# A hybrid decoder block on eight cores: norm pipeline shared by two engines, weight tiles reordered, compression operands stored by step

### What does this kernel compute?

```python
h = rms_norm(x, norm_w[0])                # x: (1, 2048, 1024)
proj = h @ w_in                           # columns: DeltaNet | Conformer | NSA
o_dn = gated_deltanet(...)                # causal convolution of 4 taps, silu, chunked delta rule
o_cf = conformer_conv(...)                # value * sigmoid(gate), 31 taps, layer norm over channels, silu
o_nsa = nsa_mixer(...)                    # compressed, selected and windowed attention
x = x + rms_norm(concat(o_dn, o_cf, o_nsa) @ w_out, norm_w[1])
x = x + rms_norm((silu(h2 @ w_gate) * (h2 @ w_up)) @ w_down, norm_w[3])   # h2 = rms_norm(x, norm_w[2])

# inside nsa_mixer: 127 blocks of 32 tokens, one every 16 tokens, for keys and for values
win_idx = np.arange(127)[:, None] * 16 + np.arange(32)[None, :]
blocks = (kv_heads(t)[:, :, win_idx] + pos).reshape(1, 2, 127, 32 * 64)
compressed = silu(blocks @ w1) @ w2
```

### What does the change do?

1. The norm of odd tiles is done by VectorE alone, in one `scalar_tensor_tensor` (times reciprocal root, times `wb`); GpSimd multiplies the even tiles only. VectorE waits for `wb` once, ahead of all.
2. A fourth bank for transposes: `acc[4]`. The eight early pieces use the other four `acc` banks.
3. In `ROWS` the conformer's tiles no longer stand together: T_DK+1 stands behind the first pair, T_DK+2 behind the second. The `between` entries move with them.
4. ScalarE stores the rows T_KC and T_VC by place in the stride: token 16n+j goes to column 128j+n. The bank is read with a step of 16 columns, the row is written in runs. `pairs` holds 8 steps of 128 columns for two parities instead of all tokens twice, and the moving operand of L783 is a run of 127 adjacent columns.

```diff
@@ -116,10 +116,11 @@
+STRIDED = T_KC, T_VC
...
-    T_SM, T_DK, T_CF, T_CF + 1, T_CF + 2, T_CF + 3, T_DK + 1, T_DZ, T_DK + 2, T_DZ + 1, T_DV, T_DZ + 2, T_DV + 1, T_DQ,
+    T_SM, T_DK, T_CF, T_CF + 1, T_DK + 1, T_CF + 2, T_CF + 3, T_DK + 2, T_DZ, T_DZ + 1, T_DV, T_DZ + 2, T_DV + 1, T_DQ,
...
-        XT, TURNED = 5, 3
+        XT, TURNED, FIRST = 5, 4, 4
...
-        turned = [cf_bank, *sm_banks]
+        turned = [cf_bank, *sm_banks, acc[FIRST]]
...
+        def bank_of(n):
+
+            return acc[n % FIRST if n < EARLY * TB else (n - EARLY * TB) % ACC]
...
-            for t in range(NT):
+            for t in range(0, NT, 2):
                 pool.wait_ge(squared, t + 1)
                 pool.tensor_tensor(xt[:, t % XT, :], xt[:, t % XT, :], wb[:, :], ALU.mult).then_inc(weighted, 1)
-                if 2 <= t < 2 + EARLY:
-                    low(t - 2)
+                if 2 <= t < 2 + 2 * EARLY:
+                    low(t // 2 - 1)
...
+                bank = bank_of(n)[:, 0:ROWS[r][1][c][1]]
+                if ROWS[r][0] in STRIDED:
+                    bank = bank.rearrange("p (n j) -> p j n", j=CMP_STRIDE)
...
-            between = {3: softplus, 9: decays, 10: cf_squares, 12: cf_root, 14: cf_out}
+            between = {2: softplus, 7: decays, 9: cf_squares, 11: cf_root, 13: cf_out}
...
-                dve.wait_ge(weighted, t + 1)
-                dve.tensor_scalar(xt[:, t % XT, :], xt[:, t % XT, :], rstd[:, t:t + 1], None, ALU.mult).then_inc(normed, 1)
-
+                if t % 2 == 0:
+                    dve.wait_ge(weighted, t // 2 + 1)
+                    dve.tensor_scalar(xt[:, t % XT, :], xt[:, t % XT, :], rstd[:, t:t + 1], None, ALU.mult).then_inc(normed, 1)
+                else:
+                    dve.scalar_tensor_tensor(xt[:, t % XT, :], xt[:, t % XT, :], rstd[:, t:t + 1], wb[:, :],
+                                             ALU.mult, ALU.mult).then_inc(normed, 1)
...
-            between = {2: small_by_token, 3: log_decay, 7: summed_decay, 11: decay_rows, 10: cf_center, 13: cf_scale}
+            between = {1: small_by_token, 2: log_decay, 5: summed_decay, 8: decay_rows, 9: cf_center, 12: cf_scale}
...
-            between = {2: turn_small, 7: sum_decays, 10: turn_decays, 9: cf_mean, 12: cf_variance}
+            between = {2: turn_small, 5: sum_decays, 8: turn_decays, 9: cf_mean, 11: cf_variance}
...
-        self.pairs = {(x, g): sb(f"pairs_{x}{g}", [P, SEQ]) for x in "kv" for g in range(2)}
+        self.pairs = {(x, g): sb(f"pairs_{x}{g}", [P, CMP_STRIDE // 2, P]) for x in "kv" for g in range(2)}
...
-                sp.dma_start(self.pairs[x, g][0:DH, :], self.proj[t][at, :]).then_inc(self.loaded[x], 16)
-                sp.dma_start(self.pairs[x, g][DH:P, 0:SEQ - 1], self.proj[t][at, 1:SEQ]).then_inc(self.loaded[x], 16)
+                by_step = self.proj[t][at, :].rearrange("d (l r n) -> d r l n", r=2, n=P)
+                for r in range(2):
+                    sp.dma_start(self.pairs[x, g][r * DH:(r + 1) * DH, :, :], by_step[:, r]).then_inc(self.loaded[x], 16)
...
-                                     self.pairs[x, g][:, 2 * l:2 * l + CMP_STRIDE * (N_CMP - 1) + 1:CMP_STRIDE],
+                                     self.pairs[x, g][:, l % (steps // 2), l // (steps // 2):l // (steps // 2) + N_CMP],
```

More of the change, by code:

```diff
@@ L200, in nth, with emptied @@
             return EARLY * c + r if r < EARLY else pieces_to[r] - len(ROWS[r][1]) + c
+        def bank_of(n):
+            return acc[n % FIRST if n < EARLY * TB else (n - EARLY * TB) % ACC]
+        def emptied(eng, n):
+            if n < EARLY * TB + FIRST:
+                wait(eng, taken, n - FIRST + 1)
+            else:
+                eng.wait_ge(taken, n - ACC + 1)
         def part(t, g):
@@ L300, in take_piece @@
                 act.wait_ge(summed, n + 1)
-                act.activation(dst, acc[n % ACC][:, 0:ROWS[r][1][c][1]], func).then_inc(taken, 1)
+                bank = bank_of(n)[:, 0:ROWS[r][1][c][1]]
+                if ROWS[r][0] in STRIDED:
+                    bank = bank.rearrange("p (n j) -> p j n", j=CMP_STRIDE)
+                act.activation(dst, bank, func).then_inc(taken, 1)
             def take(r, dst, func=ACT.Copy):
@@ L319, in take_long @@
                         act.wait_ge(row_sent[f % 2], 16 * len([t for t in longs[f % 2:f:2] if t in KEYS_VALUES]))
-                take(r, lambda at, size: row[:, f % 2, PAD + at:PAD + at + size])
+                whole = row[:, f % 2, PAD:PAD + SEQ]
+                if tile in STRIDED:
+                    by_place = whole.rearrange("p (j n) -> p j n", j=CMP_STRIDE)
+                    take(r, lambda at, size: by_place[:, :, at // CMP_STRIDE:(at + size) // CMP_STRIDE])
+                else:
+                    take(r, lambda at, size: whole[:, at:at + size])
                 if tile in KEYS_VALUES:
@@ L535, in norm @@
                 dve.wait_ge(inverted, t + 1)
-                dve.wait_ge(weighted, t + 1)
-                dve.tensor_scalar(xt[:, t % XT, :], xt[:, t % XT, :], rstd[:, t:t + 1], None, ALU.mult).then_inc(normed, 1)
+                if t % 2 == 0:
+                    dve.wait_ge(weighted, t // 2 + 1)
+                    dve.tensor_scalar(xt[:, t % XT, :], xt[:, t % XT, :], rstd[:, t:t + 1], None, ALU.mult).then_inc(normed, 1)
+                else:
+                    dve.scalar_tensor_tensor(xt[:, t % XT, :], xt[:, t % XT, :], rstd[:, t:t + 1], wb[:, :],
+                                             ALU.mult, ALU.mult).then_inc(normed, 1)
+            dve.wait_ge(wb_in, 16)
             for t in range(2):
@@ L607, in product @@
                 n = nth(r, c)
-                if k == 0 and n >= ACC:
-                    pe.wait_ge(taken, n - ACC + 1)
-                bank = acc[n % ACC][:, 0:size]
+                if k == 0:
+                    emptied(pe, n)
+                bank = bank_of(n)[:, 0:size]
                 weights, h = w_hi[:, r % SPLIT, k * P:(k + 1) * P], (h_hi[:, k, at:at + size], h_lo[:, k, at:at + size])
```

### What did one profiled run look like?

One profiled execution on the slowest core, in us unless ns is written; L12 is line 12 of the kernel. 1 busy time (PEld: TensorE's weight loads), 2 busy tenths in 40 slices (PEclk: granted clock), 3 DMA queues, 4 the chain that ended last, 5 costly groups with the idle time before them and its releaser, 6 DMA issues. The chain is left out here.

```text
span 1130.8 us, 15431 instructions; the slowest of 8 cores (1113.7 to 1130.8 us)
## 1 busy us (share of the span) xinstructions
PE 942.3 (83%) x6106; PEld 794.2 (70%) x6106; DVE 564.5 (50%) x1140; ACT 405.4 (36%) x659; POOL 260.6 (23%) x144
## 2 busy tenths in 40 slices
PE   2886999999997257846889987998999469999997
PEld 1675888888886156624667865776888359999996
DVE  3636976561000125677397369568333446443432
ACT  5645233332211112513334342452443344433432
POOL 6643212221112001401101112120001013344341
PEclk9998999999999578877787886797799689999998
DMA  6422123223221994534533532620410667444521
GB/s 216 124 76 93 57 81 102 93 79 117 84 74 75 199 224 80 148 100 80 154 116 60 144 95 74 134 70 15 85 36 15 204 256 253 179 183 170 203 75 38
DMA packets 100583, 131.79 MB, mean 117 GB/s; under 512 B 55776, under 2 KB 75424, under 8 KB 95776
## 3 DMA queue, kind: packets, MB, share of 16 engines
q1 hardware_dynamic: 97488, 118.35, 36.6%
q10 hardware_dynamic: 3024, 12.45, 2.8%
HBM read 106.70 MB, written 24.08 MB: 116 GB/s over the span
## 5 line engine op out<-in xcount | busy, mean ns | idle before, releaser
L70 PE MATMUL proj_acc<-layer_h_hi,proj_w_hi 128*128 128x512 f32 (+2 forms) x456 | 168.8, 370 | 10.6 <-POOL proj_w_lo L264 10.6
L71 PE MATMUL proj_acc<-layer_h_lo,proj_w_hi 128*128 128x512 f32 (+2 forms) x456 | 167.3, 367 | 0.0
L72 PE MATMUL proj_acc<-layer_h_hi,proj_w_lo 128*128 128x512 f32 (+2 forms) x456 | 167.1, 366 | 0.0
L264 POOL TENSOR_TENSOR proj_w_lo<-proj_w_raw,proj_w_hi 128x1024 fp32r<-128x1024 f32 x25 | 64.9, 2596 | 214.6 <-ACT proj_w_hi L282 214.5
L70 PE MATMUL out_bank<-out_h_hi,out_gu_hi 128*128 128x256 f32 x352 | 100.5, 285 | 3.7 <-POOL out_gu_lo L2100 3.7
L70 PEld LDWEIGHTS proj_acc<-layer_h_hi,proj_w_hi 128*128 128x128 f32 x456 | 86.4, 190 | 24.0 <-POOL proj_w_lo L264 10.8
L71 PE MATMUL out_bank<-out_h_lo,out_gu_hi 128*128 128x256 f32 x352 | 100.4, 285 | 0.0
L72 PE MATMUL out_bank<-out_h_hi,out_gu_lo 128*128 128x256 f32 x352 | 100.3, 285 | 0.0
L2095 POOL TENSOR_TENSOR out_w_lo<-out_w_raw,out_w_hi 128x1024 fp32r<-128x1024 f32 x22 | 73.8, 3360 | 110.6 <-ACT out_w_hi L2171 110.6
L72 PEld LDWEIGHTS proj_acc<-layer_h_hi,proj_w_lo 128*128 128x128 f32 x456 | 86.4, 189 | 13.5
L71 PEld LDWEIGHTS proj_acc<-layer_h_lo,proj_w_hi 128*128 128x128 f32 x456 | 86.5, 190 | 13.1
(11 more groups left out here) (289 smaller groups left out, 1917.0 us busy)
## 6 DMA issues: line engine op xcount, KB each, us to landing
out_gu_raw<-in_w_gate_up SPq DMA_DIRECT2D x22, 1024.0 KB, 6.4
proj_w_raw<-in_w_in SPq DMA_DIRECT2D x26, 512.0 KB, 3.5
form_bc<-rows SPq DMA_DIRECT2D x16, 768.0 KB, 6.4
out_w_raw<-in_w_down SPq DMA_DIRECT2D x22, 512.0 KB, 3.4
turn_xt<-in_x SPq DMA_DIRECT2D x16, 512.0 KB, 4.2
proj<-proj_work ACTq DMA_DIRECT2D x6, 1024.0 KB, 3.9
form_kv<-proj SPq DMA_DIRECT2D x16, 384.0 KB, 5.2
at<-form_bc SPq DMA_DIRECT2D x16, 384.0 KB, 3.1
```

The source lines that it names most:

```text
L70: pe.matmul(out, w_hi, a_hi, start=start, stop=False)
L71: pe.matmul(out, w_hi, a_lo, start=False, stop=False)
L72: return pe.matmul(out, w_lo, a_hi, start=False, stop=stop)
L264: pool.tensor_tensor(w_lo[:, r % SPLIT, :], w_raw[:, r % RAW, :], w_hi[:, r % SPLIT, :].bitcast(F32), ALU.subtract).then_inc(lo_done, 1)
```

### How long did it take before?

| what | value |
|---|---|
| time, median of 3 runs (lowest, highest) | 1133.46 us (1127.49, 1136.88) |
| the profiled execution's own time | 1132.56 us |
| its span on the slowest core (core 4) | 1130.8 us |
| spans of the 8 cores | 1113.7 to 1130.8 us |
| PE busy | 942.3 us (83%) |
| DVE, ACT, POOL busy | 564.5, 405.4, 260.6 us |
| DMA | 131.79 MB, mean 117 GB/s |

### Did it help?

The kernel now needs 1.6% less time.

The changed kernel takes 0.984 of the time of before, with an interval of 0.981 to 0.987: 1115 us where before is 1133.46. On another chip, beside some of the experiments, the same kernel gave 0.984 again (0.979 to 0.988).

A forecast was written before the change was run, and what follows sets the result against it. TensorE was taken to bound the kernel, with time won only where it waits or its work gets cheaper. The terms summed as 1132.6 - 2.7 + 1.4 - 14.4 = 1116.9, taken as 1117 us, range 1106 to 1127.

The forecast's parts named there:

- Compression, the transfers: Second stage, loads of `pairs`: 2.1 MB less at 211 GB/s, so v lands 10 us earlier and k 5 us.
- Compression, the products: L783's passes on adjacent columns: 0.111 us at full clock, 0.22 at half; v part 9.7 us instead of 14.04.
- Rows: First stage: the `w_lo` wait goes, 13.4 us with half clock; about 12 us arises at `cf_mean`; net 1.4 us slower.
- the half clock behind the wait: TensorE behind the new wait at `cf_mean`: the same 2.8 us of half clock as behind the old wait, 15 together.
- Filling: Start of the first stage: the last `h_lo` of tile 3 at about 30.6 against 33.27, first product 2.7 us earlier.
- the norms of tiles 4 and 5 cost about 5 us with one collision each: VectorE in the filling: these norms stand ahead of the last `h_lo` and take about 5 us, slowed by GpSimd.
- The sum: Whole kernel: 2.7 us won in filling, 1.4 lost in rows, 14.4 won in compression, giving 1116.9 us.
- Slow small loads, or products that don't speed up: Rival in the compression: it gives 9 us instead of 14.4, so 1122 us; chance 0.15.
- No new wait at `cf_mean`: Rival in the first stage's rows: VectorE is in time, 15 us more are won, 1102 us; chance 0.06.
- The gain is taken up later: Rival behind the compression: a chain that doesn't pass it takes half the gain, 1124 us; chance 0.18.
- Slower by 512-byte runs: Rival in the loads of `pairs`: 4096 small packets make v land later; at 60 GB/s 1142 us; chance 0.05.

The follow-up runs named there:

- doubled loads: The changed kernel with each of the 8 loads of `pairs` issued twice, first into a tile nobody reads: 0.993 of the time of before.
- The kernel with row 11: The changed kernel with `cf_mean` put ahead of row 11 instead of 9 and what follows it two rows later: 0.971 of the time of before.
- adjacent products: The kernel before, loads and stores unchanged, with L783's moving operand read as adjacent columns instead of every sixteenth: 0.995 of the time of before.

### Why was the prediction right, and where it missed?

**Compression, the transfers.** Forecast 10 us for v; on the mean of the cores it is 11.1 (60.4 to 49.3), and 7 us for k where 5 were forecast. The doubled loads show that bytes decide, at 179 GB/s by that run where 211 was taken. "DMA: Bandwidth & Descriptors" of the Trainium skill, section "Bandwidth", has 138 GB/s for a transfer of 64 KB, by which, as an estimate, v would have come only 5 us earlier. With several loads of 256 KB in flight the runs here show no such loss: it came 11.1 us earlier.

**Compression, the products.** Forecast: 0.111 us a pass at full clock and 0.22 at half, and a v part of 9.7 us bounded by VectorE's 16 terms. TensorE's windows in the changed kernel on core 4, at half clock and at full clock:

```profile
394.00:396.00 2.00, 2.00 (x11) 0.50 1.01 126
398.00:401.00 3.00, 3.00 (x29) 1.00 1.03 299
```

By the same count (2.58/11, since a pass at half clock takes 0.58 us, and 3.275/29) a pass is 0.23 us at half and 0.11 at full clock, and from v's first product to L815 it is 9.6 us on this core and 9.8 on the mean. This step held in size and in what ends it.

**Rows.** Forecast: the old wait goes, one of 12 us comes at `cf_mean`, 1.4 us slower in all. Measured 10.96 us on core 4, 10.6 on the mean of the cores, and 0.3 us faster. VectorE's order was as worked out, in the changed kernel on core 4:

```profile
104.76 21.91 DVE L471 SCALAR_TENSOR_TENSOR proj_cf_conv<-proj_cf_val,proj_taps_cf,proj_cf_conv 128x256 f32<-128x256 f32 x30
126.59 1.28 DVE L489 TENSOR_SCALAR proj_work<-proj_row,proj_taps_dn 128x2048 f32<-128x2048 f32 x1
127.91 7.13 DVE L492 SCALAR_TENSOR_TENSOR proj_work<-proj_row,proj_taps_dn,proj_work 128x2048 f32<-128x2048 f32 x3
...
138.78 21.90 DVE L471 SCALAR_TENSOR_TENSOR proj_cf_conv<-proj_cf_val,proj_taps_cf,proj_cf_conv 128x256 f32<-128x256 f32 x30
```

The second half ends at 160.7, and the forecast, counted from a row 2 that begins 0.8 us later here, had 161.8. The difference comes from the first convolution, for which I had put down 3 us of GpSimd; part of it came back right behind, where a short operation stood beside GpSimd:

```profile
93.87 7.12 DVE L492 SCALAR_TENSOR_TENSOR proj_work<-proj_row,proj_taps_dn,proj_work 128x2048 f32<-128x2048 f32 x3
100.92 2.47 DVE L516 TENSOR_TENSOR proj_decay<-proj_decay,proj_soft 128x96 f32<-128x96 f32 x1
```

So the wait itself was put 1.4 us too long against the mean. The other term that was mis-sized is the half clock behind the wait, "the same 2.8 us". TensorE behind it, in the changed kernel and then in the one with row 11:

```profile
162.25 0.80 PE L70 MATMUL proj_acc<-layer_h_hi,proj_w_hi 128*128 128x288 f32 x1
162.85 0.44 PE L71 MATMUL proj_acc<-layer_h_lo,proj_w_hi 128*128 128x288 f32 x1
...
164.53 0.32 PE L72 MATMUL proj_acc<-layer_h_hi,proj_w_lo 128*128 128x288 f32 x1
```

```profile
173.56 0.48 PE L70 MATMUL proj_acc<-layer_h_hi,proj_w_hi 128*128 128x288 f32 x1
173.88 0.29 PE L71 MATMUL proj_acc<-layer_h_lo,proj_w_hi 128*128 128x288 f32 x1
174.02 0.30 PE L72 MATMUL proj_acc<-layer_h_hi,proj_w_lo 128*128 128x288 f32 x1
```

From the start of `cf_mean` to the first pass of the row it is 1.51 us against 0.67, to the next 0.60 against 0.32, and the seven passes until the clock is full take 0.24 each against 0.133. That is 0.84, 0.28 and 0.75, 1.9 us in all (1.5 to 2.2 on the eight cores), and 10.6 and 1.9 are the 12.7 us that the later place brought, within 0.2. A short row and four small products stand here where 14 passes of 512 columns stood before. The kernel with row 11 has neither wait, and its 256.6 us in the rows price both: the old one with its half clock at 13.0 us, where 13.4 were forecast, and the new one at 12.7, where 15 were. The difference is the 0.3 us by which the rows are faster.

**Filling.** Forecast: first product 2.7 us earlier. Measured 1.5 on the mean of the cores, counted from the fifth tile's squares; by the bare starts it is 1.6, and 0.6 on core 4, where x came late:

```profile
15.11 1.06 ACT L299 ACTIVATE turn_squares<-turn_xt 128x1024 bf16<-128x1024 f32 x1 [2.51 <-DMA turn_xt<-in_x]
```

The step that failed is "the norms of tiles 4 and 5 cost about 5 us with one collision each". They take 6.0 here (24.16 to 28.04 and 29.24 to 31.33), since VectorE waits 1.06 us for GpSimd's product of tile 4, which starts late and takes 3.33 us beside VectorE:

```profile
21.93 3.33 POOL L282 TENSOR_TENSOR turn_xt<-turn_xt,turn_wb 128x1024 f32<-128x1024 f32 x1 [2.58 <-ACT turn_squares L299]
```

The run that gave tile 4 to VectorE took that wait away and got 1.7 us. In the changed kernel VectorE goes from 25.37 on without a gap, its last `h_lo` of tile 3 ends at 32.61 and the first product starts at 32.66. So VectorE's own pace sets this point, and the fourth bank moves TensorE's waits and not the first product.

**The sum.** The three places were forecast at 15.7 us and gave 17.3: 1.7 in the filling up to row 2 where 2.7 were forecast, 0.3 faster where 1.4 slower, 15.3 where 14.4. By the ratio it is 18.2 us. Alone, the parts give 0.986, 0.997 and 0.998, which multiply to 0.982; their intervals hold the 0.984 of all together. The errors of the filling (1.0) and of the rows (1.7) had opposite signs, which made the sum look better than its terms; that the sum is off by no more than 1.6 us is in part luck.

**The rivals.** *Slow small loads, or products that don't speed up*: fell, by the doubled loads and the adjacent products. *No new wait at `cf_mean`*: fell, it is 10.5 to 11.0 us in every kernel with this order. *The gain is taken up later*: fell, the column into the third stage doesn't grow where the compression gets shorter. *Slower by 512-byte runs*: fell, 4.2 MB in such runs take as long as in long ones, within the scatter of 57.9 to 61.6 us.

### What carries over to other kernels?

When a wait is removed by moving an engine's work ahead of it, work out the new schedule of that engine up to its next hand-over before crediting the gain: here 13 us went and 13 came back 50 us later, and putting the consumer two rows later, behind work that was ready, got them for good. Where an operand is read at a step of 16 bytes or more, look for a writer that can store it in order, since that can also halve what is loaded. And read a step of 1 or 2 us from the same point on all cores, not from the slowest one's span, and count it from the last point that the change can't move: here the start of a tile's squares took the arrival of x out, and 0.7 us that seemed to be the bank's with it.

### What did the runs show that I had not expected?

- Reading every fourth float32 column costs TensorE as much as every eighth or sixteenth, 0.22 us for a pass of 127 columns at full clock; every second costs nothing over adjacent, 0.11.
- Runs of 512 bytes moved at 215 GB/s, as before, when a microsecond had 56 packets and not 252.
- The half clock behind a wait cost 1.9 us here, by the passes that stood behind it, where 2.8 had been worked out for the wait of before; that one can be priced at 2.4 (13.0 less 10.6).
- A fourth bank for the transposes gathers TensorE's waits into one of 6.93 us and leaves the first product where it was.
- GpSimd's product of 1024 columns and VectorE's pass stretch each other: 2.35 to 3.33 us for the one, 1.28 to 1.99 and 2.93 for the other.
